# Products of a core's own 132 tokens in plain fp32 from the landed weights: a hybrid decoder step on eight cores

**Profile.** How to read it: one execution, slowest core, us unless ns; L and a number is a source line. 1 busy time by engine, 2 the same in 40 slices (tenths; PEclk the granted TensorE clock), 3 DMA queues, 4 the chain that set the end, 5 groups by cost and what they waited for, 6 DMA issues and landing times. The chain is left out here.

```text
span 2009.6 us, 26907 instructions; the slowest of 8 cores (1990.4 to 2009.6 us)
## 1 busy us (share of the span) xinstructions
PE 1821.5 (91%) x11415; PEld 1602.0 (80%) x11415; DVE 832.4 (41%) x1438; ACT 480.1 (24%) x648; POOL 683.0 (34%) x606
## 2 busy tenths in 40 slices
PE   5679989968999999999999999999999977977977
PEld 2445546538999899999999999999899972557976
DVE  7566577531113652313132222314631113537943
ACT  1113222313112622121212122122410011433441
POOL 2066646611331443232423233234221121013541
PEclk8679999988999999999999999999999985978988
DMA  9076676644210111211111111210111124136760
GB/s 230 2 199 186 171 214 165 168 116 129 54 52 22 42 43 43 63 43 43 43 58 48 43 43 43 63 43 22 42 43 44 42 64 153 53 105 191 224 214 12
DMA packets 168315, 179.68 MB, mean 89 GB/s; under 512 B 11505, under 2 KB 151473, under 8 KB 168196
## 3 DMA queue, kind: packets, MB, share of 16 engines
q1 hardware_dynamic: 165460, 170.53, 29.4%
q0 software_dynamic: 2384, 7.20, 1.4%
q10 hardware_dynamic: 352, 0.23, 0.1%
HBM read 171.89 MB, written 1.84 MB: 86 GB/s over the span
## 5 line engine op out<-in xcount | busy, mean ns | idle before, releaser
L896 PE MATMUL ps<-hhi,first_whi 128*128 128x344 f32 x1344 | 435.6, 324 | 10.8 <-DVE pair L1312 3.6
L897 PE MATMUL ps<-hhi,first_wlo 128*128 128x344 f32 x1344 | 431.4, 321 | 0.0
L898 PE MATMUL ps<-hlo,first_whi 128*128 128x344 f32 x1344 | 431.4, 321 | 0.0
L884 POOL TENSOR_TENSOR first_wlo<-first_wraw,first_whi 128x2048 fp32r<-128x2048 f32 x51 | 235.1, 4612 | 460.0 <-ACT first_whi L879 460.0
L896 PEld LDWEIGHTS ps<-hhi,first_whi 128*128 128x128 f32 x1344 | 254.8, 190 | 13.0 <-issue 8.7
L897 PEld LDWEIGHTS ps<-hhi,first_wlo 128*128 128x128 f32 x1344 | 254.6, 189 | 0.9 <-issue 0.2
L898 PEld LDWEIGHTS ps<-hlo,first_whi 128*128 128x128 f32 x1344 | 254.6, 189 | 0.0
L896 PE MATMUL ps<-kk,first_whi 128*128 128x344 f32 x768 | 247.1, 322 | 1.7 <-POOL first_wlo L884 1.1
L898 PE MATMUL ps<-kk,first_whi 128*128 128x344 f32 x768 | 245.5, 320 | 0.0
L897 PE MATMUL ps<-kk,first_wlo 128*128 128x344 f32 x768 | 244.4, 318 | 0.0
L879 ACT CAST first_whi<-first_wraw 128x2048 fp32r<-128x2048 f32 x52 | 99.1, 1906 | 438.7 <-PE ps L898 428.1
(11 more groups left out here) (440 smaller groups left out, 2951.7 us busy)
## 6 DMA issues: line engine op xcount, KB each, us to landing
wada<-w_ada_in SPq DMA_DIRECT2D x48, 1024.0 KB, 8.5
first_wraw<-mlp_w_in SPq DMA_DIRECT2D x32, 1024.0 KB, 6.7
e_raw<-mlp_w_in SPq DMA_DIRECT2D x32, 1024.0 KB, 6.4
wada<-w_ada_kv_in SPq DMA_DIRECT2D x8, 1024.0 KB, 6.7
first_wraw<-w_kv_in SPq DMA_DIRECT2D x8, 1024.0 KB, 6.8
xnat<-x_prompt_in SPq DMA_DIRECT2D x8, 512.0 KB, 5.8
tz<-low SPq DMA_DIRECT2D x64, 64.0 KB, 2.7
first_wraw<-ssm_w_glu_a_in SPq DMA_DIRECT2D x8, 512.0 KB, 5.9
```

Source lines behind the costliest of these rows:

```text
L884: pool.tensor_tensor(self.lo[:, n % 2], self.raw[:, n % 2], self.hi[:, n % 2].bitcast(F32), ALU.subtract).then_inc(self.lo_ready, 1)
L896: pe.matmul(out, lhs[0], rhs[0], start=first, stop=False)
L897: pe.matmul(out, lhs[1], rhs[0], start=False, stop=False)
L898: return pe.matmul(out, lhs[0], rhs[1], start=False, stop=last)
```

**Starting point.**

| | us |
|---|---|
| time, median of 3 runs | 2009.91 (2006.68 to 2012.43) |
| profiled execution: its own span, the slowest core | 2009.6 |
| spans of the eight cores in it | 1990.4 to 2009.6 |
| TensorE busy | 1821.5 (91%) |
| VectorE busy | 832.4 (41%) |
| GpSimd busy | 683.0 (34%) |
| ScalarE busy | 480.1 (24%) |
| moved by the DMAs | 179.68 MB, 89 GB/s in the mean |

**Reference program.**

```python
kv = hkv @ w_kv                                          # K and V of all tokens, 1024 -> 2048
h = x * (1.0 + scale_m) + shift_m
q = h @ attn_w_q                                         # 1024 -> 1024
o = attend(q, k, v, lam)
o = rms_norm(o, attn_subln_g) * (1.0 - lam_init)
out = o @ attn_w_o                                       # 1024 -> 1024
x = layer_norm(ALPHA * x + (1.0 + gate_m) * out)
h = x * (1.0 + scale_f) + shift_f
hid = square(relu(h @ mlp_w1))                           # 1024 -> 4096
y = layer_norm(ALPHA * x + (1.0 + gate_f) * (hid @ mlp_w2))   # 4096 -> 1024
```

**Modification.** The q projection and the whole second-layer block multiply the landed fp32 weights with an fp32 activation of 132 columns (`TW`), one `matmul` each; `two_pass` and `both` are gone, and so are the cuts of these weights, activations and hidden values. The order of slots in the first-layer block becomes K K K K q V q V q V q V, and the last keys are turned ahead of the first q slot; V is stored at the end of that block. In the second-layer block the raw buffers become 12, without cut buffers; ScalarE takes the ReLU from the accumulators, and VectorE multiplies it with them.

```diff
-RING, CUTS = 6, 4
+RING = 12
+TW = OWN + ST
...
-def two_pass(pe, out, w, x, first, last):
-
-    pe.matmul(out, w[0], x, start=first, stop=False)
-    return pe.matmul(out, w[1], x, start=False, stop=last)
...
 def first_layer_block(nc, a, m, st):
...
-        SLOTS = 2 * KS + QS
+        order = [("k", s) for s in range(KS)] + [(what, s) for s in range(KS) for what in ("q", "v")]
+        SLOTS = len(order)
...
+            def load_projection(n):
+
+                before = n - 2
+                if before < 0:
+                    st.load(sp, KV0 + n, pieces(KV0 + n))
+                elif order[before][0] == "q":
+                    st.load(sp, KV0 + n, pieces(KV0 + n), done, end[before])
+                else:
+                    st.load(sp, KV0 + n, pieces(KV0 + n), st.lo_ready, cut_of[before] + 1)
...
+            for n in range(place["v", 0] + 2, SLOTS):
+                load_projection(n)
+            sp.wait_ge(kv_free, end[SLOTS - 1])
+            row = P - NS
+            sp.dma_start(m.vn, m.v[row:row + ST, TT - 1, :]).then_inc(values_in, 16)
+            sp.dma_start(a["o_v_sample"].rearrange("b t h e -> (b t) (h e)"), m.v[row:row + ST, TT - 1, :]).then_inc(m.stored, 16)
+            sp.dma_start(a["o_v_prompt"][0].rearrange("p h e -> p (h e)"), m.v[:, TT - 2, :]).then_inc(m.stored, 16)
+            sp.wait_ge(values_in, 16)
             sp.wait_ge(m.stored, 64 + 32 + 32)
...
-                        h = (n - 2 * KS) * TPS + t
-                        x, y = both(m, g % 6)
-                        v.tensor_copy(m.q[:, h, :], x[:, 0]).then_inc(half_added, 1)
-                        v.wait_ge(half_added, h + 1)
-                        q = v.tensor_tensor(m.q[:, h, :], m.q[:, h, :], y[:, 0], ALU.add)
+                        q = v.tensor_copy(m.q[:, s * TPS + t, 0:TW], m.ps[:, g % 6, 0:TW])
...
-                    if what == "q" and n == 2 * KS and t == 0:
-                        pe.wait_ge(own_cut, 1)
+                    if g == first_q:
+                        pe.wait_ge(kv_free, end[KS - 1])
                         turn_keys(P, SEQ - P)
-                    st.wait_cut(pe, KV0 + n)
+                        pe.wait_ge(copied, 1)
+                        turn_keys(ST, SEQ)
+                        pe.wait_ge(modulated, 1)
+                    if what == "q":
+                        st.wait_landed(pe, KV0 + n)
+                        w = st.raw[:, (KV0 + n) % 2].rearrange("p (k n) -> p k n", k=KT)
+                    else:
+                        st.wait_cut(pe, cut_of[n])
+                        w = st.parts(cut_of[n], KT)
...
-                            q = two_pass(pe, m.ps[:, g % 6, 0:2 * OT], [y[:, k, cols_] for y in w],
-                                         m.oh[:, k].rearrange("p c t -> p (c t)"), *ends)
+                            q = pe.matmul(m.ps[:, g % 6, 0:TW], w[:, k, cols_], m.oh[:, k, 0:TW], start=ends[0], stop=ends[1])
...
 def layer_block(nc, a, m):
...
-        raw, whi, wlo = sb("raw", [P, RING, KT * WC]), sb("whi", [P, CUTS, KT * WC], F32R), sb("wlo", [P, CUTS, KT * WC], F32R)
+        raw = sb("raw", [P, RING, KT * WC])
...
-                if n >= RING:
-                    sp.wait_ge(lo_cut[n % 2], (n - RING) // 2 + 1)
-                sp.dma_start(raw[:, n % RING].rearrange("p (k n) -> p k n", k=k), src).then_inc(landed[n % RING], 16)
+                i = n - 1
+                if i >= RING:
+                    sp.wait_ge(used, n - RING + 1)
+                sp.dma_start(raw[:, i % RING].rearrange("p (k n) -> p k n", k=k), src).then_inc(landed[i % RING], 16)
...
+            for n in range(NUP):
+                act.wait_ge(used, NWO + n + 1)
+                if n >= 2:
+                    act.wait_ge(hid_ready, n - 1)
+                b = (n * TPS) % 8
+                act.activation(relu[:, n % 2], m.ps[:, b:b + TPS, 0:TW], ACT.Relu).then_inc(relu_ready, 1)
...
-                cut_lo(v, NWO + n + AHEAD, 1)
-                v.wait_ge(used, NWO + n + 1)
-                lo, hi = both(m, (n * TPS) % 8, TPS)
-                both_added = part[:, n % 2]
-                ch(v.tensor_copy(both_added, lo))
-                ch(tt(both_added, both_added, hi, ALU.add))
-                stt(sq[:, n % 2], both_added, 0.0, both_added, ALU.max, ALU.mult).then_inc(sq_ready, 1)
-                if n >= 1:
-                    hidden_low(n - 1)
-            hidden_low(NUP - 1)
+                v.wait_ge(relu_ready, n + 1)
+                b = (n * TPS) % 8
+                stt(hid[:, n * TPS:(n + 1) * TPS, :], m.ps[:, b:b + TPS, 0:TW], 0.0, relu[:, n % 2], ALU.max, ALU.mult
+                    ).then_inc(hid_ready, 1)
...
-                        q = two_pass(pe, m.ps[:, bank + j, 0:2 * OT], [y[:, k, j * P:(j + 1) * P] for y in w],
-                                     flat(x[:, k]), k == 0, k == KT - 1)
+                        q = pe.matmul(m.ps[:, bank + j, 0:TW], w[:, k, j * P:(j + 1) * P], m.oh[:, k, 0:TW],
+                                      start=(k == 0), stop=(k == KT - 1))
...
-                        q = two_pass(pe, m.ps[:, t, 0:2 * OT], [y[:, k, t * P:(t + 1) * P] for y in w],
-                                     flat(hid[:, f]), f == 0, f == FT - 1)
+                        q = pe.matmul(m.ps[:, t, 0:TW], w[:, k, t * P:(t + 1) * P], hid[:, f, :], start=(f == 0), stop=(f == FT - 1))
```

More of the change, by code:

```diff
@@ L872, in landed_by, with cut_hi, cut_lo, wait_landed @@
         return 32 * (glu // 2 + 1) + 16 * (n // 2 - glu // 2)
-    def cut_hi(self, act, n, done=None, count=None):
-        act.wait_ge(self.landed[n % 2], self.landed_by(n))
+    def cut_hi(self, act, n, done=None, count=None, slot=None):
+        slot = n if slot is None else slot
+        act.wait_ge(self.landed[slot % 2], self.landed_by(slot))
         if done is not None:
             act.wait_ge(done, count)
-        act.copy(self.hi[:, n % 2], self.raw[:, n % 2]).then_inc(self.hi_ready, 1)
-    def cut_lo(self, pool, n):
+        act.copy(self.hi[:, n % 2], self.raw[:, slot % 2]).then_inc(self.hi_ready, 1)
+    def cut_lo(self, pool, n, slot=None):
+        slot = n if slot is None else slot
         pool.wait_ge(self.hi_ready, n + 1)
-        pool.tensor_tensor(self.lo[:, n % 2], self.raw[:, n % 2], self.hi[:, n % 2].bitcast(F32),
+        pool.tensor_tensor(self.lo[:, n % 2], self.raw[:, slot % 2], self.hi[:, n % 2].bitcast(F32),
                            ALU.subtract).then_inc(self.lo_ready, 1)
+    def wait_landed(self, pe, slot):
+        pe.wait_ge(self.landed[slot % 2], self.landed_by(slot))
     def wait_cut(self, pe, n):
@@ L1054, in modulate @@
     return q
-def two_pass(pe, out, w, x, first, last):
-    pe.matmul(out, w[0], x, start=first, stop=False)
-    return pe.matmul(out, w[1], x, start=False, stop=last)
-def both(m, bank, banks=1):
-    return [m.ps[:, bank:bank + banks, h * OT:(h + 1) * OT] for h in range(2)]
 def first_layer_block(nc, a, m, st):
@@ L1120, in first_layer_block @@
         TT, KS, QS, TPS = SEQ // P + 1, D // WC, D // WC, WC // P
-        SLOTS = 2 * KS + QS
+        order = [("k", s) for s in range(KS)] + [(what, s) for s in range(KS) for what in ("q", "v")]
+        SLOTS = len(order)
+        place = {x: n for n, x in enumerate(order)}
+        cut_of = {n: KV0 + sum(what != "q" for what, _ in order[:n]) for n, (what, _) in enumerate(order) if what != "q"}
         groups = [(n, "k", t, ck) for ck in range(NCH) for n in range(2) for t in range(TPS)]
-        groups += [(n, "k", t, ck) for n in range(2, KS) for ck in range(NCH) for t in range(TPS)]
-        groups += [(n, "v", t, 0) for n in range(KS, 2 * KS) for t in range(TT)]
-        groups += [(n, "q", t, 0) for n in range(2 * KS, SLOTS) for t in range(TPS)]
+        groups += [(n, what, t, ck) for n, (what, _) in enumerate(order) if n >= 2
+                   for ck in range(NCH if what == "k" else 1) for t in range(TT if what == "v" else TPS)]
         end = [max(g for g, x in enumerate(groups) if x[0] == n) + 1 for n in range(SLOTS)]
+        first_q = groups.index((place["q", 0], "q", 0, 0))
         rows = m.v[:, TT - 1, :]
@@ L1142, in pieces @@
             else:
-                w, s = (wk, n - KV0) if n < KV0 + 2 * KS else (wq, n - KV0 - 2 * KS)
-                parts, src = KT, w[:, :, s * WC:(s + 1) * WC]
+                what, s = order[n - KV0]
+                s += KS * (what == "v")
+                parts, src = KT, (wq if what == "q" else wk)[:, :, s * WC:(s + 1) * WC]
             return [(st.raw[:, n % 2].rearrange("p (k n) -> p k n", k=parts), src)]
@@ L1155, in _ @@
                     st.load(sp, 1, pieces(1))
-            for n in range(2, KV0 + 2 * KS + 2):
-                st.load(sp, n, pieces(n))
[L1158 to L1164, removed]
+            def load_projection(n):
[6 more added lines that the diff above has]
+                    st.load(sp, KV0 + n, pieces(KV0 + n), st.lo_ready, cut_of[before] + 1)
+            for n in range(2, KV0):
+                st.load(sp, n, pieces(n))
```

(155 more changed lines are left out.)

37 lines of the change are left out of this document (16 added, 21 removed).

**Outcome.** The kernel now needs 2.7% less time.

The changed kernel took 1957.61 us (median of 4 runs, 1955.53 to 1957.69) beside 2010.41 us of the kernel before (median of 4, 2006.68 to 2012.43): a ratio of 0.9734, 95% interval 0.9721 to 0.9746, 52.8 us less. The forecast was 1970 us.

The account below looks back on a forecast made before the run. TensorE was not the whole limit in the q projection and second-layer block; VectorE held the up stage. From 2010 us, 32 off the second-layer block and 8 net off the q projection gave 1970 us, range 1956 to 1986.

Parts of the forecast that it names:

- VectorE holds the up stage: Up stage of the second-layer block: VectorE, busy 72.3 of 78.5 us splitting, adding and squaring, sets its length, not TensorE.
- Two records over 132 columns cost 264/272 of today's pair: Plain fp32 products step like fp32r passes of equal columns: factor 0.97, 4.0 us per MLP slot.
- Up and down stage with what lies between: Second-layer block: about 64 us each plus 1.5 us between them, 129.5 instead of 144.5, 15 us less.
- Prologue and output projection: Start of the second-layer block: output projection 8 us less, its input's cast and split an estimated 3 us less.
- The norm behind it: Norm after the output projection in the second-layer block: an estimated 3 us less.
- The last gate: Gate at the end of the second-layer block: an estimated 3 us less.
- The q projection, net of the later V store: First-layer block: 27.5 us becomes 16 plus 1 for copying key rows; about 3 given back; net 8 us less.
- The end of that stage: End of the q projection's stage: storing 512 KB of V last gives about 3 us back.
- 12 slots would keep ahead: Second-layer block's weight loads: at 265 GB/s a 1 MB slot takes 4 us, keeping ahead of 4.0 us products.
- the half clock: Rival: dense plain fp32 runs at half clock, some 640 products cost 160 us more, 2130 us; held unlikely, slower overall 0.03.
- the milder way: Milder rival: weights stream slower than 4 us a slot, costing 10 to 15 us, still faster; no chance given.

**Why the prediction was right, and where it was short.**

The changed kernel takes 52.8 us less (1957.61 us, ratio 0.9734, 0.9721 to 0.9746); 40 were forecast. The direction and the places were right; one price was too high.

**The main cause.** The second-layer block, which multiplied split weights in two fp32r passes, fell from 222.5 to 177.4 us: 45 of the 53 us. With that block alone replaced in the kernel before, it took the same 177.4 us. Its gain has two halves. First, 17 us came back when only GpSimd's subtractions of weights were moved to VectorE, and 3 more when no low part was computed at all (block 205.6 and 202.5 us). Second, the last 25 us came with plain fp32 itself: cheaper records (6.6 us in the down stage alone, 64.2 to 57.6), products without a cast ahead of them, and no halves to add; how much each of the last two gives was not measured.

**"VectorE holds the up stage": right as to the engine, incomplete as to why.** The prediction put it to VectorE's work, 72.3 busy us of 78.5. TensorE did wait for VectorE, 11.3 us in one piece at the end of the stage, for the last squared ReLU. But this instruction, 0.44 us of work, showed as busy for up to 4.6 us whenever it started while GpSimd was subtracting a weight slot. With the subtractions moved onto VectorE, so that it had twice as many, all squares took 0.44 us, VectorE was busy for 61.6 us, the wait fell to 1.7 us and the stage took 68.6 us. The Trainium skill, in "SBUF — State Buffer", section "Who interferes with whom", says that a VectorE instruction with two SBUF inputs contends with a GpSimd instruction that reads SBUF, and that the later one blocks fully. The trace agrees: started 0.26 us later, the square took 4.63 us instead of 0.44, and no addition with a PSUM operand was held up, 7 of which started within a subtraction. The sum didn't suffer, since the change takes both away.

**"Two records over 132 columns cost 264/272 of today's pair": the step that missed.** The prediction held a plain fp32 product to step like an fp32r pass of equal columns. It read this from a burst of eight fp32 records with 136 columns in a norm, 1.19 us, which hold a slower first step and the 0.28 us of the last record. The steps between them were shorter. These are the last six records of that burst (kernel before, core 4):

```profile
1990.24 0.86 PE L2118 MATMUL ps<-xo,ones 128*128 128x136 f32 x6
```

Less the last one's 0.28 us that is five steps of 116 ns, where an fp32r pass of as many columns (272) stepped at 125: the burst already showed the cheaper record. Measured over 512 records: 57.6 us in plain fp32, 64.2 us in fp32r with 272 columns, 62.4 us in fp32r with 264. So the ratio is 0.90, not 0.97; the columns make 0.97 of it, and plain fp32 in place of fp32r passes the rest. The 66 us of the down stage before, from which the forecast scaled, also had 1.5 to 2 us of slow clock at its start: behind the 11.3 us wait the granted clock was 0.50 for the first 2 us (core 4), and the first 64 passes took 9.5 to 10.1 us on the eight cores, where the next 64 took 8.0. Up and down stage with what lies between took 117 us (58.0, 1.0 and 57.9) where 129.5 were forecast. These 12.6 us are as much as the gap between 1970 and 1957.6; what the other terms missed by nearly cancels out.

**The other terms.** Prologue and output projection were to give 11 us and gave 11.4 (41.7 to 30.3). The norm behind it was to give 3 and gave about 2: from its first square to the up products that run on without a pause, 11.6 us before and 9.8 after, on the profiled cores. The last gate was to give 3 and gave 2.6 (7.6 to 5.0), and the rest of the block 0.9 more (16.6 to 15.7). The q projection, net of the later V store, was to give 8 and gave 7.2 (239.2 to 232.0 us from the first layer's last hidden products to the attention); putting its slots between the V slots is 2 of these, since with the q slots last the stretch took 234.2 us (mean of three cores), 1.4 to 1.9 of them waiting for a landing. The end of that stage did give 3 us back: 6.3 us from the first of the final stores to the next block's first load, where the key store had 3.3.

**Weights.** That 12 slots would keep ahead was right, but 6 do too: with 6 slots the block took 177.4 us as well. The six added slots gave nothing.

**The rivals.** Plain fp32 did not fall to the half clock: the down stage ran at a granted clock of 1.00, that is 2.4 GHz, with TensorE busy in all of it. Weights that stream too slowly, the milder way, cost nothing either: no product of the up or down stage waited for a landing.

**What to carry to other kernels.**

When a small VectorE instruction has a median far over its minimum, look for the GpSimd instruction beside it before counting VectorE's work; here, moving GpSimd's subtractions to the "busier" engine lowered that engine's busy time too (72.3 to 61.6 us in the up stage). Split arithmetic in fp32r against plain fp32 is to be compared by the step from one record to the next (not by a burst's length over its count, which holds its start and its end), together with the casts, subtractions and additions that the split brings: here plain fp32 was cheaper in the step at equal columns (113 against 122 ns) and needs none of the rest. Deepen a ring only where a wait for a landing is on the chain.

**What the runs showed of the hardware.**

A plain fp32 product of 128 x 128 weights shows as two records, and each stepped at 113 ns with 132 columns at full clock; as twice 132 columns at 2.4 GHz are 110 ns, it pays 2 to 3% over its columns. An fp32r pass pays about a tenth: 125 ns for 272 columns (113 at 2.4 GHz), 122 for 264 (110), and 118 for 256 (107), from the V copies of core 0 of the changed kernel, each behind 24 such passes:

```profile
1639.77 0.42 DVE L1361 COPY xv<-ps 128x256 f32<-128x256 f32 x1 [2.42 <-PE ps L904]
1642.61 0.42 DVE L1361 COPY xv<-ps 128x256 f32<-128x256 f32 x1 [2.42 <-PE ps L904]
1645.44 0.42 DVE L1361 COPY xv<-ps 128x256 f32<-128x256 f32 x1 [2.41 <-PE ps L904]
```

The length of the row that one pass reads is not the reason. In the changed kernel a norm multiplies 344 columns in plain fp32 between fp32r passes of the same 344 columns (core 5, granted clock 1.00):

```profile
641.03 4.79 PE L968 MATMUL ps<-kt,ones 128*128 128x344 f32 x16
...
646.12 0.32 PE L902 MATMUL ps<-hhi,first_whi 128*128 128x344 f32 x1
...
647.54 0.32 PE L902 MATMUL ps<-hhi,first_whi 128*128 128x344 f32 x1
```

The 16 plain records, less the 0.45 us of the last one, step at 289 ns, where twice 344 columns at 2.4 GHz are 287: 1%. The nine fp32r passes between the two last lines step at 158 ns, where 344 columns are 143: again a tenth. So the tenth goes with fp32r passes; what in them costs it stays open.

Loads of 1 MB weight slots ran at 304 GB/s with a DMA share of 0.99 beside the changed kernel's up products. In its output projection they ran at 276 GB/s and 0.97, in that of the kernel before at 265 GB/s and 0.96.
